# Down-projection weights of 14 expert pairs asked for by ScalarE, on its own DMA queue

**Profile.** The page is one execution under the profiler, slowest core; times in us unless marked ns, Lnnn a source line. Parts: engine busy times, 40 slices in busy tenths (PEclk is TensorE's granted clock), DMA queues, the critical chain, the costliest instruction groups (busy, mean ns, idle before and its releaser), DMA issues. The chain is left out here.

```text
span 1213.1 us, 11466 instructions
## 1 busy us (share of the span) xinstructions
PE 1048.5 (86%) x4528; PEld 545.9 (45%) x4528; DVE 456.4 (38%) x770; ACT 185.9 (15%) x485; POOL 115.9 (10%) x167
## 2 busy tenths in 40 slices
PE   6999999998998999998999299987888389998880
PEld 4777444545444546776556233333323133333330
DVE  4118854557633124002315743432223123432224
ACT  0115443324111300111101001000000001000001
POOL 4000001122132100000000101000000000000002
PEclk9999999998999999999999599998989799998985
DMA  8111130412131633203053769999999989999976
GB/s 243 62 53 68 60 110 1 140 39 78 70 105 48 221 138 133 73 17 125 1 219 139 307 264 423 429 426 427 427 427 426 420 348 426 425 427 427 425 310 240
DMA packets 55396, 277.50 MB, mean 229 GB/s; under 512 B 13232, under 2 KB 15152, under 8 KB 43184
## 3 DMA queue, kind: packets, MB, share of 16 engines
q1 hardware_dynamic: 42928, 262.30, 53.5%
q0 software_dynamic: 5040, 9.45, 2.0%
q10 hardware_dynamic: 7376, 5.03, 1.4%
HBM read 273.34 MB, written 18.61 MB: 241 GB/s over the span
## 5 line engine op out<-in xcount | busy, mean ns | idle before, releaser
L837 PE MATMUL bank<-arena 128*64 128x512 f32 x1568 | 366.4, 626 | 73.5 <-DMA arena<-in_exp_w_up_dram 18.3
L482 PE MATMUL bank<-arena 128*128 128x512 f32 x640 | 283.5, 599 | 5.0 <-DMA arena<-in_w_in_dram 1.5
L837 PEld LDWEIGHTS bank<-arena 128*64 128x64 f32 x1568 | 123.7, 143 | 303.3 <-issue 279.2
L482 PEld LDWEIGHTS bank<-arena 128*128 128x128 f32 x640 | 120.1, 191 | 153.5 <-issue 147.6
L470 PE MATMUL bank<-arena 128*128 128x288 f32 x640 | 159.3, 412 | 1.3 <-DVE arena L1513 1.3
L470 PEld LDWEIGHTS bank<-arena 128*128 128x128 f32 x640 | 122.9, 193 | 36.0 <-DVE arena L1513 1.7
L1269 ACT ACTIVATE arena<-bank 128x512 f32<-128x512 f32 (+5 forms) x135 | 61.6, 493 | 361.2 <-PE bank L470 113.2
L1466 ACT ACTIVATE arena<-bank,arena 128x512 f32<-128x512 f32 x17 | 11.7, 687 | 442.2 <-PE bank L837 442.2
L1920 DVE TENSOR_SCALAR arena<-arena 128x512 f32<-128x512 f32 x17 | 7.3, 427 | 162.7 <-ACT arena L1466 162.7
L1937 DVE SCALAR_TENSOR_TENSOR arena<-bank,arena 128x512 f32<-128x512 f32 x34 | 25.5, 751 | 95.7 <-PE bank L837 87.6
L1922 DVE RECIPROCAL arena<-arena 128x512 f32<-128x512 f32 x17 | 57.0, 3353 | 0.6
(11 more groups left out here) (290 smaller groups left out, 892.0 us busy)
## 6 DMA issues: line engine op xcount, KB each, us to landing
arena<-in_exp_w_gate_dram SPq DMA_DIRECT2D x34, 2048.0 KB, 33.4
arena<-in_exp_w_up_dram SPq DMA_DIRECT2D x32, 2048.0 KB, 32.2
arena<-in_exp_w_down_dram SPq DMA_DIRECT2D x32, 2048.0 KB, 27.4
arena<-in_w_in_dram SPq DMA_DIRECT2D x7, 2048.0 KB, 8.4
out_dram<-arena SPq DMA_DIRECT2D x4, 1024.0 KB, 10.4
arena<-in_w_mem_k_dram SPq DMA_DIRECT2D x2, 2048.0 KB, 10.0
arena<-in_w_mem_v_dram SPq DMA_DIRECT2D x2, 2048.0 KB, 8.5
arena<-in_w_out_dram SPq DMA_DIRECT2D x2, 2048.0 KB, 13.9
```

The lines of the kernel that those rows point to most:

```text
L482: ins = mm(b[:, :], x, w[:, k, :], start=k == 0, stop=k == KC - 1)
L837: ins = mm(bank[own, :], x[:, k, own], w[j][:, k, cols], start=k == 0, stop=k == nk - 1)
```

**Starting point.**

| | us |
|---|---|
| median of 3 runs | 1212.28 (1211.46 to 1213.69) |
| the profiled execution | 1214.86, span 1213.1 |
| PE busy | 1048.5 (86%) |
| DVE busy | 456.4 (38%) |
| ACT busy | 185.9 (15%) |

**Computes.**

```python
def one_block(args):                      # the rows of one expert
    toks, e = args
    xb = x_pad[toks]                      # rows x 1024
    hb = jax.nn.silu(xb @ w_gate[e]) * (xb @ w_up[e])   # 1024 x 512 each
    return hb @ w_down[e]                 # 512 x 1024
...
yb = yb.reshape(P, D) * row_w[:, None]
return zeros.at[row_tok].add(yb)[:N]
```

**Modification.** SyncE no longer asks for the down parts of pairs 1 to 14. ScalarE does, with `load_down(i + 1)` right behind the exponential of pair i (behind the loop of the extra pass for i = 8), and so on ScalarE's queue. It reads the expert numbers into registers itself, and then waits for the same reads of gate. The down parts of pairs 0 and 15 stay with SyncE, as do all gate and up parts and the parts of the extra pass.

```diff
+            def load_down(i):
+                e = [2 * i, 2 * i + 1]
+                if i >= 2:
+                    act.wait_ge(order_ready, 1)
+                    e = [act.value_load(order_i[0:1, 2 * i + j:2 * i + j + 1], min_val=0, max_val=NE - 1) for j in range(2)]
+                for j in range(2):
+                    q = part_place(i, 4 + j)
+                    act.wait_ge(SP_.g_full, i)
+                    act.dma_start(part_out[q % NPART], weights_of(2, e[j])).then_inc(w_ld[q % NPART], 16)
+
             act.wait_ge(near_std, 1)
             for i in range(PAIRS):
                 exp_gate_rows(SP_, i, 0, near[:, 0, 0:1] if i == 0 else table[:, 0, i:i + 1])
+                if i != OVER_AFTER and i + 1 < PAIRS - 1:
+                    load_down(i + 1)
                 if i == 0:
                     act.wait_ge(table_ready, 1)
                 own_rows(xg[i % 3], table[:, 2, i:i + 1], xm_ready)
...
                     over_loop(act, over_pair)
+                    load_down(i + 1)
...
-                for m in range(4 if i == 1 else 0, 6 if i < PAIRS - 1 else 2):
-                    if part_place(i, m) == part_place(OVER_AFTER, 0) + NPART:
+                for m in range(4 if i == 1 else 0, 4 if i < PAIRS - 1 else 2):
+                    if part_place(i, m) == part_place(OVER_AFTER, 2) + NPART:
                         over = load_over()
                     freed(i, m, over)
                     load_part(i, m, e[m % 2])
```

More of the change, by code:

```diff
@@ L442, in encoder, with weights_of @@
         over_weights = pass_weights(OVER_AFTER)
+        which_name = ("exp_w_gate", "exp_w_up", "exp_w_down")
+        def weights_of(which, e):
+            if isinstance(e, int):
+                return a[which_name[which]][0, e].rearrange("(p k) n -> p k n", p=P)
+            return a[which_name[which]][0][bass.ds(e, 1)].rearrange("o (p k) n -> p (o k) n", p=P)
         @block.tensor
@@ L995, in _ @@
             sp.dma_start(cmvN, a["cache_mem_v"][0, 0].rearrange("(m p) h d -> p m (h d)", p=P)).then_inc(ldcm, 16)
-            which_name = ("exp_w_gate", "exp_w_up", "exp_w_down")
             reads = (SP_.g_full, SP_.u_full, SP_.dn_full)
@@ L999, in _ @@
             per_pass = (1, 1, 2)
[L1001 to L1005, removed]
             def load_part(i, m, e):
```

**Effect.** Change in run time: +0.79%.

The changed kernel takes 1221.28 us (median of 5 runs, 1219.82 to 1225.55) against 1212.28 us: +9.0 us, a ratio of 1.0079 with a 95% interval of 1.0058 to 1.0100, or 7.0 to 12.1 us. The span of its profiled execution is 1219.5 us, 6.4 us over that of before (1213.1); the profiled execution of before took 1214.86 us and so was itself 2.6 us above its median, while that of the changed kernel took its median.

The account below looks back on a forecast made before the run. The prediction took the transfer of expert weights to bound the kernel from about 707 to 1176 us. Its terms, 6 + 3 = +9 less a little for vanishing waits, gave 1220.5 us, range 1214 to 1227.

Parts of the forecast that it names:

- Transfers bind, and no byte less is moved: From about 707 to 1176 us the expert-weight transfer binds; the change moves no byte less and starts no transfer earlier.
- In the middle it costs nothing, since the sum of bytes is kept: Mid-stream, down lands some 20 us before PE reads it, gate and up 9.8 us later, at no cost.
- At the end, gate of pair 15 starts near 1163.5 instead of 1156.1 us: At the end, up of pair 14 lands late, so PE reaches gate 15 later; with the work after it, +5.5 to +7.5 us.
- the 1145: Near the stream's end: up of pair 14 was to land near 1145 us in place of 1136 us.
- share about equally: Assumption that two queues split the engines about equally, so gate and up land two parts, 4.19 MB or 9.8 us, later.
- From there the work is as long, or 1.7 us shorter without the slow gate matmuls: From gate of pair 15 on, PE's work was to be as long as before, or 1.7 shorter.
- Two delays start the stream later, +3: Down of pair 1 waits for the first exponential (+1), down of pair 9 for the extra pass (+2 to +3).
- The tail term: Loss at the end of the kernel from up of pair 14 landing late: +5.5 to +7.5 us, entered as 6.
- the +9 of the sum: Whole kernel: 6 for the late end plus 3 for the two delays, less a little for waits that vanish.
- The strongest way to the other side: Rival: two queues pack the engines better by 1.5% over 460 us, giving 1205.5 us; chance of faster 0.12.

**Why the prediction was right.**

The main cause: the down parts of pair 14, the last but one of the 16 pairs of experts, overtake its up parts, so that PE gets up of pair 14 8.5 us later (1145.01 against 1136.54) and still has up, the turns and down of that pair to do when gate of pair 15 lands. With the down parts of pair 14 alone put back behind up, the whole loss vanished (1210.9 us against 1211.8 for the kernel before); with them alone moved to ScalarE, the kernel before lost 5.9 us; with them alone moved ahead of up on SyncE's own queue, it lost 10.5 us. The change as a whole lost 9.0 us. What makes the 3.1 us between 5.9 and 9.0 is open. The other 13 pairs by themselves cost nothing that could be measured (at most 1.8 us by the interval), and the intervals of the two losses overlap (3.9 to 8.0 and 7.0 to 12.1 us). In the traces of these two kernels, up of pair 14 ends 1.0 us later in the changed one, since it took 9.91 instead of 7.09 us, and the last down takes 1.7 us longer.

- "Transfers bind, and no byte less is moved." Right. The windows show a DMA share of 1.00 to 1.01 and 422 to 428 GB/s before and after, and the stream ends at the same time, at most 0.9 us earlier. The one window that does not fit is the extra pass, 970 to 980 us, where the share was 0.49 before and 0.60 after. A down part landed 14.9 us behind its issue instead of 27.4, and that bought nothing.
- "In the middle it costs nothing, since the sum of bytes is kept." Right. With 13 of the 14 pairs left on ScalarE's queue, the ratio of the time to the kernel before was 0.9997 (0.9979 to 1.0015), though up had waits of up to 6.6 us late in that kernel. PE needs 23.3 us for a pair without waits, and the transfers 29.5 (six parts of 2.10 MB at 426 GB/s). So PE catches up 6 us a pair where the weights let it: in the kernel with pair 14 put back, up of pair 13 started 8.7 us later than before (1114.44 against 1105.74), and gate of pair 15, two pairs on, started at 1155.9 us as before. A late part costs time only where too few pairs are left behind it to catch up.
- "At the end, gate of pair 15 starts near 1163.5 instead of 1156.1 us." Right in kind and size: 1164.3 us in the changed kernel, 1163.3 with one pair on ScalarE. The way there was up of pair 14 near 1145 us, then up, turns and down without a wait. Up started at 1145.01 us, but took 9.91 us and not 8.8. The working behind the 1145 does not quite give it: two parts or 9.8 us later than 1136.5 is 1146.3 us, and the measured delay was 8.5 us. The two queues were to share about equally; where both were full, SyncE's had 56%.
- "From there the work is as long, or 1.7 us shorter without the slow gate matmuls." The trace shows the shorter: gate of pair 15 ran in half of a stretch of 13.95 us instead of 8.78. Both kernels then ran the last down matmuls in 8.78 us. The tail term thus measured 8.2 - 1.8 = 6.4 us, inside the 5.5 to 7.5 that I gave it.
- "Two delays start the stream later, +3": down of pair 1 was to be asked for 1 us later, behind the first exponential, and down of pair 9 2 to 3 us later, behind the exponential and the copy of the extra pass. This step fails. ScalarE asked for down of pair 1 at 707.78 us, 0.02 us behind the start of the exponential, against 707.43 before. It asked for down of pair 9 at 976.95 us, 1.4 us behind the start of the exponential of the extra pass (975.59) and before the copy had ended; SyncE had asked at 977.89 us, as that exponential started (977.90). So this delay was there, at about half the size given, but PE had read gate of the extra pass 2.3 us earlier. Of these, 0.7 us are gate matmuls that ran faster: PE had waited 5.70 us ahead of them instead of 16.55, and the granted clock in 970 to 972 us was 1.00 instead of 0.50. The other 1.6 us are an earlier start (967.15 against 968.73); the kernel with pair 14 put back has it too (966.06), the two in which SyncE asks for down of pair 9 do not (968.47 and 969.66), and its cause stays open. In sum the term measured 0, for the end of the stream shows no delay.

So one term of the sum, the tail, gives the 6.4 us by which the two spans differ, and the other gives nothing. That the medians differ by 9.0 us and meet the +9 of the sum is therefore partly luck. The remaining 2.6 us are the excess of the profiled execution of before over its median; no trace of a typical execution of before is at hand that would place them. A candidate is the last down stage: it took 8.78 us in the trace of before, and 7.09 us in the kernel with pair 14 put back. That would be 1.7 of them, and it is only argued. What decides between 8.78 and 7.09 us there is open. It is not a wait: all five kernels had only the short ones of 0.9 and 0.8 us between up and down of pair 15, and yet the changed kernel, the one with down first on one queue and the profiled one of before took 8.78 us.

The strongest way to the other side, better packing by two queues, did not come: the same 426 GB/s with one queue and with two. The Trainium skill, "DMA: Bandwidth & Descriptors", section "Issuing engines are not separate DMA queues", says that transfers of several issuing engines run on the same 16 engines and interleave, and that only issue time is saved. These traces agree that no bandwidth is gained, with a DMA share of 1.01 in both kernels; issue time is not what the change turned on.

**What to carry to other kernels.**

When the transfers bind, as they do here, look at a second queue as a change of order: it brought no bandwidth, and it changed who goes first. Whatever overtakes makes something else late. No order that was run here beat the one of reading. In the middle of a long stream that was free, since the compute engine has slack in each stage and catches up. At the end it costs the work that is still left behind the late part, so look at the last two stages first.

**What the runs showed of the hardware.**

ScalarE can issue a transfer while its previous activation is still running: it asked at 707.78 us, with the exponential from 707.76 to 708.45 us, and at 976.95 us, with the copy from 976.17 to 977.31 us. That is not the rule in this kernel. For pairs 2 to 8 and 10 to 14, where ScalarE reads the expert numbers into registers in between, it asked 1.2 to 1.5 us behind the start of the exponential and so 0.5 to 0.8 us behind its end, and the copy started 1.5 to 1.8 us later for it. SyncE, in the kernel before, had asked as the exponential started (733.51 and 733.52 us in pair 1). This delay cost nothing here: with the down parts of 13 pairs asked for by ScalarE the ratio of the times was 0.9997. One such request, for pair 3, in the timeline of ScalarE:

```profile
757.06 0.69 ACT L1468 ACTIVATE arena<-bank,arena 128x512 f32<-128x512 f32 x1 [19.73 <-PE bank L846]
758.30 0.85 ACTq L1483 DMA_DIRECT2D arena<-in_exp_w_down_dram  x2
```

The granted clock of PE fell in waits, and stretched the matmuls behind them: 32 matmuls took 9.91 us behind a wait of 4.74 us in the changed kernel, 8.78 us behind 2.60 and 7.09 us behind 1.63 in that of before. The length of the wait alone does not give the loss: they took 9.30 us behind the longest wait, 11.42 us, but 7.09 us behind 2.79 (at 806.44 us, in the kernel before). In 1140 to 1150 us the granted clock was 0.50, its lower level of 1.2 GHz, in the kernel that waited 11.42 us (up to 1147.38 us), and 1.00 (2.4 GHz) in the kernel that ran through. The late part so costs PE some slower matmuls too. These are the windows of PE (busy, granted clock, DMA share, GB/s) of the kernel with down first on one queue, and then of that with pair 14 put back:

```profile
1140.00:1150.00 10.00, 2.62 (x7) 0.50 1.02 433
```

```profile
1140.00:1150.00 10.00, 9.22 (x50) 1.00 1.00 422
```

The clock also fell once without a long wait: in 4 us at the start of the last down matmuls (1174 to 1178 us in the kernel before) it was 0.57 in three of the five traces (of the kernel before, the changed one, and the one with down first on one queue) and 1.00 in the other two, behind the same waits of 0.9 and 0.8 us. These are longer windows around that start in the kernel before, and then in that with pair 14 put back:

```profile
1170.00:1180.00 10.00, 8.30 (x34) 0.83 0.55 223
```

```profile
1170.00:1180.00 10.00, 7.83 (x36) 1.00 0.36 146
```
